# First loads reordered, sums of squares on TensorE, and eight unread matmuls at the start of an 8-core encoder block

### What does this kernel compute?

```python
# x (4, 4096, 1024) f32, one layer
x = x + 0.5 * swiglu(rms_norm(x, g1), w_gate1, w_up1, w_down1)     # hidden width 2816
h = rms_norm(x, g2)
v, gate_b, gate_c, u = split(h @ w_in)
y_a = gate_b * causal_conv3(gate_c * v)
y_b = scale * per_group_linear(trailing_mean(u) - u)               # windows 2, 4, 8, 16
x = x + concat(y_a, y_b) @ w_out
x = x + 0.5 * swiglu(rms_norm(x, g3), w_gate2, w_up2, w_down2)
return rms_norm(x, g4)

def rms_norm(x, g):  return x * rsqrt(mean(x * x) + 1e-6) * g
def swiglu(h, wg, wu, wd):  return (silu(h @ wg) * (h @ wu)) @ wd
```

### What was edited?

x is stored as blocks of 512, 256, 256, 512, 264 and 256 tokens. The gains go through ScalarE's queue. The loads become: A; the first half of B (B1, 256 tokens); slab 0 in quarters, released by the third quarter of A; slab 1 in quarters; the second half of B (B2), released by the second quarter of slab 1; slab 2, released by the last quarter of slab 1. For A and B1 TensorE adds up the squares itself (8 matmuls with `ones` into one bank, in place of the adds on VectorE), and after A's come 8 matmuls of 512 columns whose result nobody reads. The first two slabs are worked in the order A, B1 on slab 0; A, B1 on slab 1; B2 on slab 0, B2 on slab 1. The ordering model keeps everything else off ScalarE between an `ln` and its `exp`.

```diff
-XPIECES = (("l", "r"), ("a",), ("a",), ("l",), ("r",))
+XPIECES = (("l", "r"), ("l", "r"), ("a",), ("l",), ("r",))
+XBLOCKS = (512, 256, 256, 512, 264, 256)
+NWARM = 8
...
                 for op in cand.get(e, ()):
+                    if locked and e == "act" and op.name != "exp":
+                        continue
...
+            if op.name == "ln":
+                locked = True
+            elif op.name == "exp":
+                locked = False
...
+        def norm_by_pe(t, bank, late):
+            W = t.W
+            for c in range(DC):
+                i = nxt("sq", NSQ)
+                S.add("act", lambda e, i=i, c=c: e.activation(out=sq[:, i, 0:W], in_=x_ap(t, c), func=AF.Square),
+                      reads=x_reg(t, c), writes=[("sq", i)], name="sq", cost=ns_act(W))
+                S.add("pe", lambda pe, i=i, c=c: pe.matmul(banks[bank][:, 0:W], lhsT=ones[:, :], rhs=sq[:, i, 0:W],
+                                                         start=(c == 0), stop=(c == DC - 1)),
+                      reads=[("sq", i), ("ones",)], writes=[("ps", bank)], name="ss", cost=ns_pe(W), floating=True)
+            norm_apply(t, bank, G_FFN1, False, late, 0.0)
+            return i
...
-        load_const(gains[:, :, :], gains_d[:, :, :], ("c_gains",), 0)
-        load_x(A)
-        xb = load_x(B)
-        load_slab(("gu", 1, 0), parts=4, after=[xb[2]])
-        load_slab(("gu", 1, 1), parts=2)
-        load_slab(("gu", 1, 2))
+        B1, B2 = B.part("B1", 0, 256, "l"), B.part("B2", 256, 256, "r")
+        load_const(gains[:, :, :], gains_d[:, :, :], ("c_gains",), 0, eng="act")
+        xa = load_x(A)
+        load_x(B1)
+        load_slab(("gu", 1, 0), parts=4, after=[xa[2]])
+        load_slab(("gu", 1, 1), parts=4)
+        load_x(B2, after=[slab_ops["gu", 1, 1][1]])
+        load_slab(("gu", 1, 2), after=[slab_ops["gu", 1, 1][3]])
...
-        initial_norm(A)
-        initial_norm(B)
-        gateup(1, [A, B], 1, wide=[0])
+        last = norm_by_pe(A, float_bank(), -30000.0)
+        for k in range(NWARM):
+            S.add("pe", lambda pe: pe.matmul(banks[NROT - 1][:, :], lhsT=ones[:, :], rhs=sq[:, last, :], start=True, stop=True),
+                  reads=[("sq", last), ("ones",)], writes=[("ps", NROT - 1)], name="warm", cost=430.0)
+        norm_by_pe(B1, float_bank(), -20000.0)
+        first = [(0, A, 2), (0, B1, 1), (1, A, 1), (1, B1, 0), (0, B2, 1), (1, B2, 0)]
+        for n, (s, t, nf) in enumerate(first):
+            if n == 2:
+                initial_norm(B2)
+            gu_work(s, get_slab(("gu", 1, s)), t, nf)
+        gateup(1, [A, B], 2, begin=2)
```

More of the change, by code:

```diff
@@ L285, with part @@
 class TileD:
+    def part(self, name, lo, w, piece):
+        t = TileD(self.i)
+        t.name, t.W, t.tok0 = name, w, self.tok0 + lo
+        t.col, t.xcol = self.col + lo, self.xcol + lo
+        t.xpieces = t.pieces = (piece,)
+        t.sq = []
+        return t
     def __init__(self, i):
@@ L397, in build_program @@
         slab_slot = {}
+        slab_ops = {}
         def load_slab(name, parts=1, after=()):
@@ L404, in load_slab @@
             step = n // parts
+            ops = slab_ops[name] = []
             for q in range(parts):
-                S.add("pool",
+                ops.append(S.add("pool",
                       lambda e, slot=slot, lo=q * step, hi=(q + 1) * step, off=off: e.dma_start(
@@ L410, in load_slab @@
                       dma_key=("ring", slot, q), name=f"ld{name}", nbytes=128 * 4 * step,
-                      extra_deps=after if q == 0 else ())
+                      extra_deps=after if q == 0 else ()))
             return slot
@@ L466, in norm_finish, with norm_apply @@
                   reads=[("sqf", k), ("ones",)], writes=[("ps", bank)], name="ss", cost=ns_pe(W), floating=True)
+            norm_apply(t, bank, gi, final, late, step)
+        def norm_apply(t, bank, gi, final, late, step):
+            W = t.W
             S.add("act", lambda e, t=t, bank=bank, W=W: e.activation(out=rstd_ap(t), in_=banks[bank][:, 0:W], func=AF.Ln,
@@ L524, in gu_work, with gateup @@
                 fi += take
-        def gateup(k, tiles, skew, wide=(), hooks={}):
-            work = [(s, tiles[0]) for s in range(skew)]
+        def gateup(k, tiles, skew, wide=(), hooks={}, begin=0):
+            work = [(s, tiles[0]) for s in range(begin, skew)]
             for t in tiles[1:]:
-                work += [(s, t) for s in range(skew)]
+                work += [(s, t) for s in range(begin, skew)]
             for s in range(skew, 11):
@@ L718, in initial_norm @@
             norm_finish(t, G_FFN1, late=late, step=step)
-        A, B, C, Dt, E = tiles
-        load_const(gains[:, :, :], gains_d[:, :, :], ("c_gains",), 0)
-        load_x(A)
-        xb = load_x(B)
-        load_slab(("gu", 1, 0), parts=4, after=[xb[2]])
-        load_slab(("gu", 1, 1), parts=2)
-        load_slab(("gu", 1, 2))
+        def norm_by_pe(t, bank, late):
+            W = t.W
+            for c in range(DC):
[7 more added lines that the diff above has]
+            return i
+        A, B, C, Dt, E = tiles
+        B1, B2 = B.part("B1", 0, 256, "l"), B.part("B2", 256, 256, "r")
[6 more added lines that the diff above has]
+        load_slab(("gu", 1, 2), after=[slab_ops["gu", 1, 1][3]])
         load_const(convw[:, :, :], convw_d[:, :, :], ("c_convw",), 1)
@@ L729, in build_program @@
         load_const(invc[:, :, :], invc_d[:, :, :], ("c_invc",), 3)
-        initial_norm(A)
-        initial_norm(B)
-        gateup(1, [A, B], 1, wide=[0])
+        last = norm_by_pe(A, float_bank(), -30000.0)
[8 more added lines that the diff above has]
+            gu_work(s, get_slab(("gu", 1, s)), t, nf)
+        del slab_slot["gu", 1, 0]
+        del slab_slot["gu", 1, 1]
+        gateup(1, [A, B], 2, begin=2)
         load_const(poolw[:, :, :], poolw_d[:, :, :], ("poolw",), 4, eng="pool")
@@ L817, in _prep_inputs @@
         parts, lo = [], 0
-        for w in WIDTHS:
+        for w in XBLOCKS:
             parts.append(src[lo:lo + w].transpose(2, 1, 0).reshape(128, DC * w))
```

### What did one profiled run look like?

The page is one execution under the profiler, slowest core; times in us unless marked ns, Lnnn a source line. Parts: engine busy times, 40 slices in busy tenths (PEclk is TensorE's granted clock), DMA queues, the critical chain, the costliest instruction groups (busy, mean ns, idle before and its releaser), DMA issues.

```text
span 1136.8 us, 17229 instructions; the slowest of 8 cores (1132.8 to 1136.8 us)
## 1 busy us (share of the span) xinstructions
PE 1097.4 (97%) x6280; PEld 613.7 (54%) x6280; DVE 416.4 (37%) x808; ACT 311.0 (27%) x626; POOL 50.5 (4%) x99
## 2 busy tenths in 40 slices
PE   1999999999999999999999999999999999999995
PEld 0444444444444444444446766676676576666654
DVE  4311121247774212132435222222877722222225
ACT  4211111125534114111236212112455421111112
POOL 1000000000000000000000000000000000000000
PEclk9999999999999999999999999999999999999998
DMA  8974332633562635326492762215709626322024
GB/s 185 171 127 80 55 58 41 112 65 60 99 108 54 112 74 125 54 49 103 86 204 105 114 124 52 52 28 90 122 1 144 117 40 111 71 54 54 12 52 150
DMA packets 23171, 99.93 MB, mean 88 GB/s; under 512 B 2736, under 2 KB 6960, under 8 KB 16944
## 3 DMA queue, kind: packets, MB, share of 16 engines
q0 software_dynamic: 13680, 81.93, 41.9%
q1 hardware_dynamic: 9408, 16.90, 4.6%
HBM read 172.32 MB, written 8.42 MB: 159 GB/s over the span
## 4 chain that ended last, share of the span: by engine, by line
PE 95%; DMA 2%; DVE 1%; ACT 0%; issue 0%; SPq 0%; DVEq 0%; ACTq 0%; POOLq 0%
PE ps L426 89%; PE ps L434 6%; DMA xs<-xT 1%; DVE hb L474 1%; DMA ring<-wst 1%; DVE xs L474 0%; SPq L708 0%; PE ps L464 0%; ACT rstd L470 0%; ACT silu L494 0%; ACT rstd L467 0%; DVE hid L497 0%; ACT sq L441 0%; DVE xs L680 0%; DVE acc L457 0%
## 5 line engine op out<-in xcount | busy, mean ns | idle before, releaser
L426 PE MATMUL ps<-hb,ring 128*128 128x512 bf16 (+2 forms) x3800 | 666.6, 337 | 1.4 <-DVE hid L497 1.0
L426 PEld LDWEIGHTS ps<-hb,ring 128*128 128x128 bf16 x3800 | 371.6, 98 | 290.3 <-issue 1.9
L426 PE MATMUL ps<-hid,ring 128*128 128x512 bf16 (+2 forms) x2040 | 357.6, 337 | 1.2 <-DVE xs L680 1.2
L497 DVE TENSOR_TENSOR hid<-silu,ps 128x512 bf16<-128x512 f32 (+2 forms) x220 | 127.6, 583 | 429.1 <-PE ps L426 393.5
L426 PEld LDWEIGHTS ps<-hid,ring 128*128 128x128 bf16 x2040 | 199.5, 98 | 156.8 <-issue 1.5
L494 ACT ACTIVATE silu<-ps 128x512 f32<-128x512 f32 (+2 forms) x220 | 112.6, 515 | 438.9 <-PE ps L426 409.7
L441 ACT ACTIVATE sq<-xs 128x512 bf16<-128x512 f32 (+2 forms) x160 | 84.6, 544 | 290.2 <-DVE xs L552 246.7
L552 DVE SCALAR_TENSOR_TENSOR xs<-ps,xs 128x512 f32<-128x512 f32 (+2 forms) x80 | 46.7, 586 | 166.9 <-PE ps L426 164.8
L407 POOL DMA_DIRECT2D ring<-wst x94 | 49.7, 533 | 1031.0 <-PE ps L426 824.4
L434 PE MATMUL ps<-hb,ring 128*128 128x512 bf16 (+2 forms) x360 | 69.8, 345 | 9.8 <-DMA ring<-wst 9.2
L474 DVE SCALAR_TENSOR_TENSOR hb<-xs,gains_sb,rstd 128x512 bf16<-128x512 f32 (+2 forms) x120 | 68.3, 641 | 10.3 <-ACT rstd L470 10.1
(11 more groups left out here) (34 smaller groups left out, 167.0 us busy)
## 6 DMA issues: line engine op xcount, KB each, us to landing
ring<-wst POOLq DMA_DIRECT2D x48, 1024.0 KB, 12.4
ring<-wst POOLq DMA_DIRECT2D x32, 704.0 KB, 6.4
xs<-xT SPq DMA_DIRECT2D x12, 512.0 KB, 10.0
ring<-wst POOLq DMA_DIRECT2D x8, 768.0 KB, 9.7
outT<-xs SPq DMA_DIRECT2D x12, 512.0 KB, 8.9
xs<-xT SPq DMA_DIRECT2D x4, 264.0 KB, 5.0
outT<-xs SPq DMA_DIRECT2D x4, 264.0 KB, 2.2
ring<-wst POOLq DMA_DIRECT2D x4, 256.0 KB, 7.8
```

The source lines that it names most:

```text
L426: ins = pe.matmul(banks[bank][:, 0:W], lhsT=l, rhs=r, start=(i == 0), stop=(i == n - 1))
L497: S.add("dve", lambda e, si=si, bu=bu, W=W, t=t, f=f: e.tensor_tensor(out=hid_ap(t, f), in0=silu[:, si, 0:W], in1=banks[bu][:, 0:W], op=AL ...
```

### What were the times without the change?

| | |
|---|---|
| time, median of 3 runs | 1137.92 us |
| the profiled execution's own time | 1138.38 us |
| its span, slowest core (core 1) | 1136.8 us |
| spans of the 8 cores | 1132.8 to 1136.8 us |
| granted TensorE clock | 0.996 to 0.997 |
| TensorE busy | 1097.4 us (97%) |
| VectorE, ScalarE, GpSimd busy | 416.4, 311.0, 50.5 us |
| chain that ended last | TensorE 95%, DMA 2%, VectorE 1% |

### What was expected?

TensorE was taken to bound the kernel: start 18.7 + 0.7 + 1.5 + 0.5 = 21.4 us instead of 28.4, a gain of 7.0 us kept to the end. Forecast 1130.9 us, range 1128.0 to 1134.0.

### Did it help?

Faster: a run takes 0.6% less time than it did.

The changed kernel takes 1130.79 us (median of 11 runs) where the kernel before takes 1138.22 us beside it (median of 11): 7.4 us less. The ratio is 0.994, with a 95% interval of 0.9932 to 0.9949. The medians are of all runs; the ratios, their intervals and the "compared runs" of the experiments leave out executions in which the cores of a die ran at a lower clock than the others.

A forecast was written before the change was run, and what follows sets the result against it.

The forecast's parts named there:

- TensorE bounds the kernel: From 42.26 us on, TensorE's chain has 83 matmuls in 17.91 us without a gap; only that stream's start can move.
- Start at 18.7 us: First gate/up matmul starts near 18.7 us, where it was 24.66 us, because slab 0 is issued earlier.
- 1 us for contention with the load of B1: Slab 0's first quarter: about 1 us added to its 6.05 us landing, as B1's loads run beside it.
- slow first stretch: First gate/up matmuls before the change: 16 in 6.12 us, 0.38 us each; the unread matmuls should save most of it.
- 0.7 us for B in halves: Gate/up start: 128 matmuls of 0.1136 us in place of 64 of 0.216 us, a cost of 0.7 us.
- 1.5 us of waits for B2's norm: Gate/up start: B2 lands only near 35 us, so 1.5 us is allowed for TensorE waiting on its norm.
- 0.5 us for quarters of the slab: Gate/up start: an allowance of 0.5 us for slab quarters.
- TensorE is bound everywhere behind, so it should last to the end: Rest of the kernel: the 7.0 us gained at the start stays to the end, giving 1130.9 us.
- the 7.0 us predicted for it: Start of gate/up: equivalent stall-free start at 21.4 us instead of 28.4 us, a gain of 7.0 us.
- the way to the other side: Start: late loads, B1's sums or B2's norm hold TensorE 8 us or more, 1139 us; chance of slower 0.04.

The follow-up runs named there:

- second set: The changed kernel, unaltered, timed again on another chip beside the same kernel without its 8 unread matmuls: 1133.24 us (median of 7).
- first set: The changed kernel's first timing, beside the kernel before at 1138.22 us: 1130.79 us (median of 11).

### Why was the prediction right in its time, and what it missed?

**What was said: TensorE bounds the kernel, so time won before its stream gets going is kept to the end.** Held. The kernel fell from 1138.22 to 1130.79 us, and on core 1 the shift of 6.94 us that stands at the first down matmul (180.23 against 173.29 us) is 6.95 us at 555 us. The main cause of the outcome is that the first gate/up matmul starts earlier: 24.66 us before, 18.80 us after on core 1, 5.9 of that core's 7.9 us. It does so because slab 0 is issued at 11.4 instead of 18.5 us. With that release moved back behind the half of B that is loaded first, and all else of the change kept, the kernel took 1137.84 us beside a kernel before of 1139.07 us: most of the gain gone.

**Start at 18.7 us: slab 0 issued near 11.6 us, 6.05 us to land, 1 us for contention with the load of B1, the first half of B.** Held: 18.80 us on core 1 and 18.77 us on core 5. The landing took 6.3 us on core 1 and 7.2 us on core 5. That the contention was so small is owed to halving B. With the early release alone, and all of B loaded at once, the first quarter took 8.9 to 10.3 us to land and the kernel won 2.1 us only. Where A's norm would have held the start was not tried: VectorE begins A's `hb` at 15.1 to 16.3 us in the changed kernel, at 17.2 to 18.3 us with the early release alone, and no run has the early slab and halved B without the sums on TensorE. The Trainium skill, "DMA: Bandwidth & Descriptors", section "SWDGE vs HWDGE vs iDMA", says that the two kinds of queue feed different internal queues of each DMA engine, which are served in turn. The traces agree as far as they go: the landing grows from 6.5 us at most with a quarter of a tile of x or less under way to 10.3 us with a whole tile; that the queues take turns is not seen in them.

**The eight unread matmuls save most of the slow first stretch.** Held. TensorE's first matmuls run at 0.427 us for 512 columns, the 1.2 GHz level; later ones at 0.216 us, the 2.4 GHz level. In the changed kernel nearly all unread matmuls run at the slow pace on core 1 (the last starts at 18.4 us) and the gate/up matmuls behind them at the fast one. Without the unread ones the stretch from the first gate/up to the first down matmul is 156.1 to 157.7 us over 16 core traces, with them 154.5 us on 14 of 16, and the median span of a core on one chip is 1130.5 against 1128.4 us. Of these 2.1 us the slow pace is about 1.3: leaving the unread matmuls out also makes the ordering model put the matmul of B2's norm 8 matmuls later, and TensorE then waits 0.96 us for B2's `hb` (B2 is the second half of B). The profile's granted clock reads 1.00 in the slow first stretch of the kernel before and can't be used there; starts of matmuls can. It does show the fall after an idle gap: 0.70 and 0.61 where, with slab 0 released behind B1, the slab came 3.6 us after TensorE's last matmul, and 0.66 behind a gap of 1.5 us on another core of that run. The Trainium skill, "TensorE: Matmul & The Clock Gate", Part 1, gives the same two levels, 1.2 GHz by default and 2.4 GHz when busy; the 0.427 and 0.216 us here agree with them.

**Costs: 0.7 us for B in halves, 1.5 us of waits for B2's norm, 0.5 us for quarters of the slab.** The sum, 2.7 us, was close to what the stretch shows: 704 matmuls at 0.216 us are 152.1 us, the stretch is 154.5, so 2.4 us. Inside it the terms differ, so that the sum came out right is in part luck. The halves are as said, 128 x 0.1136 - 64 x 0.216 = 0.7 us. B2's norm costs 1.1 us: the first 32 half-size matmuls on B2 take 4.76 us, where the full pace would be 3.6 us. Quarters of the slab cost nothing that shows; instead TensorE waits 0.41 us at about 28 us for the first silu, behind a table load, and three matmuls of B1's sum stand among the gate/up ones (0.33 us).

**What was missed.** "TensorE is bound everywhere behind, so it should last to the end" took the rest as unchanged. But the lock, which keeps other work off ScalarE between a norm's Ln and its Exp, acts in the whole kernel. With it alone the kernel took 1137.72 us beside 1139.07, and the stretch from the first down matmul to the end is 954.6 to 955.0 us instead of 956.3 to 956.6. In the changed kernel 1.0 us of this is left: it has the whole 1.45 us up to the last norm's matmul, and loses 0.5 us again in the 9 us behind it, 0.35 us of which stand between the Exp and VectorE's last scaling (0.45 instead of 0.10 us). The start alone gives 6.94 us on core 1, against the 7.0 us predicted for it; with the lock's share core 1 gains 7.9 us and the kernel 7.4. Second, the range was drawn from the traces of one execution, and single cores differ more between executions than that: a late B2, 4.6 us of idle TensorE on one core, was named in the prediction as part of the way to the other side, and it does happen, if not so strongly. In the profiled execution of a second set it set the time, 1133.24 us, in the upper part of the range. One of nine compared runs of the first set took 1137.49 us and one of five of the second 1137.18 us, outside the range, with one core far behind most others; these have no trace.

**The two groups of cores.** The four slower cores before (first gate/up matmul at 24.3 to 24.7 us, the other four at 21.5 to 21.8) are the ones that set the time: they gained 6.6 to 7.9 us of span, the others 5.8 to 7.2. In each pair 0/1, 2/3, 4/5, 6/7 one core has its slab 2.5 to 3 us before the other; after the change the difference is 0.7 to 1.8 us. The Trainium skill, "HBM Reference", section "Specifications (TRN2)", says that the two cores of a domain share its bandwidth. The pairs in the trace fit that, but no run here had one core of a pair alone.

### What carries over to other kernels?

Find the first load that the busiest engine waits for, and look at what released its issue and what is in flight beside it: moving the release 7 us forward took 2.1 us off the kernel while 2 MB of not yet needed data were in flight, and brought the first real matmul 5.9 us forward on the slowest core once half of that was put behind it. Matmuls that nobody reads are worth their place only if they fill time that is idle anyhow and real ones follow at once; here about 1.3 us. Where a model orders the instructions, look at the order again after every edit: here taking eight matmuls out moved another one, and that was worth 0.96 us. And put a small norm's matmul in TensorE's order only where its data are surely there, or the one core on which they come late sets the time of all eight.

### What did the runs show of the hardware?

- The granted clock reads 1.00 from the start of the trace though the first 16 gate/up matmuls of the kernel before took 0.38 us each; here the pace had to be read from the starts of matmuls.
- An idle gap of TensorE of 3.6 us, and one of 4.6 us, brought the granted clock down to 0.61 to 0.70 in the following windows of 5 us; a gap of 1.15 us did not. Between these the gap alone does not tell: one of 1.53 us did (0.66, 14 matmuls started in 5 us), one of 1.86 us on another core of the same run did not (1.00, 23 matmuls).
- A table load of ScalarE took 1.28 us, and the next activation started 0.01 to 0.02 us behind it, as in 612.78 + 1.28 against 614.08 us. The Trainium skill, "ScalarE: Activation LUTs", section "What ACT_TABLE_LOAD costs", gives the same 1283 ns and a drain of about 1380 ns on top; the trace has no such gap here, and the measurement decides.
- The same DMA of the first quarter of a slab took 3.7 to 6.5 us to land with a quarter of a tile of x or less under way, 5.5 to 7.7 us beside half a tile of x and 8.9 to 10.3 us beside a whole tile.
